# Attention slots of an encoder block: the products with V ahead of the scores of step s+2

**Profiler page.** How to read it: one execution, slowest core, us unless ns; L and a number is a source line. 1 busy time by engine, 2 the same in 40 slices (tenths; PEclk the granted TensorE clock), 3 DMA queues, 4 the chain that set the end, 5 groups by cost and what they waited for, 6 DMA issues and landing times.

```text
span 3295.9 us, 61262 instructions; the slowest of 8 cores (3279.1 to 3295.9 us)
## 1 busy us (share of the span) xinstructions
PE 2911.0 (88%) x18917; PEld 1119.4 (34%) x19216; DVE 1702.5 (52%) x2654; ACT 2479.2 (75%) x2946; POOL 484.0 (15%) x347
## 2 busy tenths in 40 slices
PE   3888884999999989988899999889999999899888
PEld 2555541333333333323333333233333333233233
DVE  3455542333333348888876113477761323777743
ACT  1555554777777799987888888888888899888532
POOL 4554533334433100000000000000000000000000
PEclk8888887999999999999999999999999999999889
DMA  8343315444444344423233113133331411333444
GB/s 180 108 154 109 103 58 141 121 132 119 120 121 117 86 95 99 127 91 108 86 89 92 41 52 125 54 86 89 89 92 52 129 39 59 90 88 92 124 123 138
DMA packets 150760, 330.91 MB, mean 100 GB/s; under 512 B 18928, under 2 KB 54000, under 8 KB 144240
## 3 DMA queue, kind: packets, MB, share of 16 engines
q1 hardware_dynamic: 135808, 287.65, 28.7%
q0 software_dynamic: 5424, 30.94, 5.9%
q10 hardware_dynamic: 9216, 8.39, 0.7%
HBM read 320.09 MB, written 59.77 MB: 115 GB/s over the span
## 4 chain that ended last, share of the span: by engine, by line
PE 67%; ACT 15%; issue 8%; DVE 6%; DMA 2%; ACTq 1%; POOL 0%; DVEq 0%; SPq 0%; POOLq 0%
PE ps L872 22%; PE ps L839 11%; ACT P L916 10%; PE ps L823 8%; PE ps L838 8%; PE ps L822 6%; PE ps L203 3%; PE ps L213 2%; DVE acc L993 2%; PE ps L173 2%; PE ps L883 2%; PE ps L226 1%; DVE xn L387 1%; ACT eb L955 1%; PE ps L225 1%
## 5 line engine op out<-in xcount | busy, mean ns | idle before, releaser
L916 ACT ACTIVATE P<-ps 128x1024 bf16<-128x1024 f32 x2048 | 1986.0, 1027 | 357.7 <-PE ps L823 220.5
L993 DVE TENSOR_TENSOR acc<-acc,P 128x512 f32<-128x512 f32 x1008 | 695.2, 690 | 220.0 <-ACT P L916 181.4
L838 PE MATMUL ps<-P,vb 64*128 64x512 bf16 x4096 | 615.4, 379 | 0.2 <-PE ps L838 0.2
L839 PE MATMUL ps<-P,VA 64*128 64x512 bf16 x4096 | 610.2, 378 | 0.0
L823 PE MATMUL ps<-qc,KA 64*128 64x512 bf16 x2048 | 397.8, 384 | 72.3 <-DMA qc<-q_scr 32.1
L822 PE MATMUL ps<-qc,kb 64*128 64x512 bf16 x2048 | 399.3, 385 | 65.4 <-ACT P L916 49.8
L872 PE MATMUL ps<-yT,W 128*128 128x512 bf16 x1541 | 399.5, 385 | 35.9 <-issue 9.5
L839 PEld LDWEIGHTS ps<-P,VA 64*128 64x128 bf16 x4096 | 204.5, 95 | 166.0 <-issue 8.0
L838 PEld LDWEIGHTS ps<-P,vb 64*128 64x128 bf16 x4096 | 210.7, 95 | 139.5 <-issue 9.5
L822 PEld LDWEIGHTS ps<-qc,kb 64*128 64x128 bf16 x2048 | 110.1, 93 | 407.5 <-issue 386.5
L872 PEld LDWEIGHTS ps<-yT,W 128*128 128x128 bf16 x1664 | 138.5, 98 | 292.3 <-issue 176.7
(11 more groups left out here) (143 smaller groups left out, 2540.5 us busy)
## 6 DMA issues: line engine op xcount, KB each, us to landing
W<-w_scr SPq DMA_DIRECT2D x336, 256.0 KB, 2.7
xf<-x_T SPq DMA_DIRECT2D x16, 2048.0 KB, 10.8
kxf<-x_T SPq DMA_DIRECT2D x16, 2048.0 KB, 10.7
kb<-k_scr SPq DMA_DIRECT2D x128, 256.0 KB, 3.2
vb<-v_scr SPq DMA_DIRECT2D x128, 256.0 KB, 3.7
w_scr<-w_all POOLq DMA_DIRECT2D x84, 256.0 KB, 4.3
g_scr<-gst ACTq DMA_DIRECT2D x64, 128.0 KB, 1.8
ktb<-tab_b SPq DMA_DIRECT2D x16, 512.0 KB, 11.8
```

The source lines that it names most:

```text
L838: return p.e.matmul(out, lhsT=f.vb[i % 4][r, (kt % 8) * 128:(kt % 8 + 1) * 128], rhs=rhs, start=start, stop=stop)
L839: return p.e.matmul(out, lhsT=g.VA[r, kt, 64 * m:64 * m + 128], rhs=rhs, start=start, stop=stop)
L916: a.e.activation(out=f.P[n % RP][:], in_=g.PS[n % 2][:], func=AF.Exp, scale=0.125).then_inc(f.a_p, 1)
L993: v.e.tensor_tensor(out=acc[:], in0=acc[:], in1=P[:, 0:512], op=ALU.add).then_inc(f.v_acc, 1)
```

**Timings so far.**

| | before |
|---|---|
| Time, three runs | 3293.4, 3294.9, 3496.8 us; median 3294.9 |
| Profiled execution, its own time | 3296.92 us |
| Its span, slowest core (6) | 3295.9 us |
| Spans of the cores | 3279.1 to 3295.9 us |
| TensorE matmul busy | 2911.0 us, 88% |
| ScalarE busy | 2479.2 us, 75% |
| VectorE busy | 1702.5 us, 52% |
| GpSimd busy | 484.0 us, 15% |
| Chain that ended last | PE 67%, ACT 15%, issue 8%, DVE 6%, DMA 2% |
| Granted TensorE clock, core 6 | 0.953 over the span, 0.99 to 1.00 from 800 to 3100 us |

**Task.**

```python
h = rms_norm(x, norm_mix)                       # x (2, 8192, 1024) float32
aq, ak, av, bq, bk, bv, ga, gb = split_cols(h @ w_in)
# A: 8 query heads of 64 on 2 key/value heads, q and k normed and rotated
sc = einsum('bkgqd,bksd->bkgqs', aq, ak) / 8
oa = einsum('bkgqs,bksd->bkgqd', softmax(sc), av)
# B: 4 heads, each with two 64-wide score maps on one 128-wide value head
p  = softmax(einsum('bhcqd,bhcsd->bhcqs', bq, bk) / 8)
ob = einsum('bhqs,bhse->bhqe', p[:, :, 0] - lam * p[:, :, 1], bv)
ob = rms_norm(ob, subln_b) * (1 - lambda_init)
y  = sig(ga) * (oa @ w_proj_a) + sig(gb) * (ob @ w_proj_b)
x  = x + y @ w_out
h  = rms_norm(x, norm_ffn)
x  = x + (silu(h @ w_gate_ffn) * (h @ w_up_ffn)) @ w_down_ffn
return rms_norm(x, norm_final)
```

**Patch.** In each slot the scores of step s+2 move from ahead of the products with V to behind them; the jobs and the single matmuls still stand last. No instruction is added or removed, and no wait is changed.

```diff
@@ att_tensor
     for s in range(s0, min(s1, NSLOT)):
-        if s + 2 < NSTEP:
-            scores_half(g, f, p, s + 2, 0)
-            scores_half(g, f, p, s + 2, 1).then_inc(f.p_s, 1)
 
 
         steps = PLAN.pv[s - s % 2]
...
                         ins.then_inc(f.p_pv, len(steps))
                     else:
                         ins.then_inc(f.p_h, 1)
+        if s + 2 < NSTEP:
+            scores_half(g, f, p, s + 2, 0)
+            scores_half(g, f, p, s + 2, 1).then_inc(f.p_s, 1)
         for it, m in PLAN.jobs[s]:
             job_waits(g, f, p, it, m)
```

**Estimate beforehand.** The prediction took TensorE as the limit in the attention slots, with its work nearly without gaps. It put the sum of its three small terms at about zero, 3294.9 + 3 = 3298 us, range 3272 to 3325 us.

**Outcome.** About level: a run takes 0.34% less time than it did.

The changed kernel takes 3283.2 us (median of 20 runs) against 3295.6 us before (20 runs): the ratio of the undisturbed runs is 0.9966, 95% interval [0.9952, 0.9981], about 11 us faster. The profiled execution took 3282.53 us; its slowest core, 7, spans 3281.4 us, at a granted clock of 0.956.

A forecast was written before the change was run, and what follows sets the result against it.

The forecast's parts named there:

- Between two scores there stand the same jobs, and the products with V of one slot later: Attention slots: normally the same four matmuls with V, so distances from scores to scores and exponential to scores stay unchanged.
- The products with V never wait on the newest exponential in either order: Attention slots: neither the old nor the new order makes products with V wait for the newest exponential.
- The third term: At 32 chunk boundaries slot 4's double products slip ahead of waiting scores, gaining up to 0.4 us each, 13 us.
- The second term: B chunks: jobs held by VectorE are reached up to 0.43 us sooner, wait longer; 5 to 13 us, mostly taken back.
- The first term: Jobs right behind scores, 0.22 us instead of 0.43 to 0.53; 12.5 us issue stalls, 79 places, may go or grow.
- The strongest way to the other side: Scores-to-jobs switch dearer than V-to-jobs by 0.07 us in 1,024 even slots: 3365 us; slower by over 2%, chance 0.06.
- The sum: Whole kernel: the small terms together come to about zero, 3294.9 + 3 = 3298 us.

**Why the time fell by 11 us where 3 us more were forecast.**

**The main cause.** The gain is made where one chunk of 64 steps ends and the next begins. Turning the order in slots 0 to 5 of each chunk alone gave 0.9957 [0.9945, 0.9969] of the time before, the full change 0.9966; turning it in slots 6 to 63 alone gave 3299.6 us, no gain. The 31 edges (from the first scores of a chunk to those of its tenth step) became 17.1 us shorter in sum. Two changes of the order make it up.

- The old chunk's end (slots 0 and 1). The products with V of slot 0 run ahead of scores that wait, and the old chunk's last products stand ahead of a pair of scores: on the edge read here they come 1.08 us behind slot 0's scores for 1.73. ScalarE's logarithms and VectorE's copies, for which they are the last operand, start sooner. With slots 0 and 1 turned alone the edges became 11.2 us shorter in sum, and the time was 0.9962 of that before.
- The new chunk's start (slots 4 and 5). The first eight products, whose operands are there, no longer stand behind scores that wait for an exponential: PE's 1.04 us of idle time there became 0.16 us. Taken by itself this gave 5.6 us at the edges with slot 4 alone and 2.7 us with slots 4 and 5; between slots 0 to 5 and slots 0 and 1 it is 6.0 us.

**A part of it comes by way of the clock.** With the order turned at the edges, TensorE's granted clock was higher in most of these kernels. The mean over cores and undisturbed runs was 0.9560 before (16 runs; 0.9562 in 8 more), 0.9571 with the full change (14 runs), 0.9586 with slots 0 to 5 turned (6 runs), 0.9581 with slots 0 and 1 (3 runs), 0.9578 with slot 4 (6 runs) and 0.9560 with slots 4 and 5 (2 runs). In the profiled executions the edges spent 31.3 us at clock 0.5 before, 18.8 us with the full change, 14.2 us with slots 0 to 5, 21.0 us with slots 0 and 1 and 30.7 us with slots 4 and 5. From the difference between cores of one execution, 0.45 us of edge for each us at clock 0.5, an estimate is that 5.6 of the full change's 17.1 us, 7.6 of the 17.2 us with slots 0 to 5 and 4.6 of the 11.2 us with slots 0 and 1 went with the clock. Without that share slots 0 and 1 are worth some 6.6 us, slots 4 and 5 some 2.4 us, and both some 9.6 us: the parts then nearly add. That the clock fell less often because the waits at the edges are shorter is likely, but no run here separates the two; a wait of 1.65 us at one place was followed by a fall on one core and by none on another.

TensorE and ScalarE took their work in the order of their queues in the rows read here, and that is what the edge turns on. ScalarE idled 1.08 us ahead of a logarithm while the scores for its next exponential, started 1.25 us before that logarithm, were there. The Trainium skill, TensorE: Matmul & The Clock Gate, section "Step-by-step: what each phase is for", says that "the MATMULs themselves stay in program order" and that only weight loads are pulled ahead. The trace agrees: eight matmuls with finished operands stood behind a pair of scores for 1.04 us and were not run.

**"Between two scores there stand the same jobs, and the products with V of one slot later": held.** In the settled part of an A chunk nothing moved: in an early one the lead over the kernel before was 1.10 us at step 8 and 1.09 us at step 64, and inside of all A chunks the sum is -1.5 us.

**"The products with V never wait on the newest exponential in either order": held**, and it is the reason for the gain at the edges, where the scores do wait on it.

**The third term, that the first products of a chunk slip in front of scores that wait, "up to 0.4 us each, 13 us": the right mechanism, but sized at about twice its worth, and the larger part of the edge was given nothing.** This is the step that failed. The new chunk's first products in front of the waiting scores, turned alone, gave 5.6 us at the edges (slot 4) and 2.7 us (slots 4 and 5), not 13. What the prediction left out is the old chunk's end: it didn't follow the last products to what waits for them, the logarithms, the copies, the eviction behind the copies, and through those the next exponential. Slots 0 and 1, which it didn't name, gave 11.2 us by themselves, a part of it by the clock, which it didn't name either. That its 13 us lie near the 17.1 us of all edges is luck: a term too large stood in for one that was missing.

**The second term, jobs that wait longer for VectorE in B chunks, 5 to 13 us: held in kind, and in size as far as can be told.** PE's waits of jobs for VectorE's running sum went from 8.0 us in 8 places to 14.7 us in 25, on a core with all records, and to 15.0 us in 25 with the inside alone turned, and were 7.4 us in 8 with the edges alone turned. The inside of B chunks became 5.8 us longer. In the thirteenth chunk, a B chunk that holds the first projections as jobs, it took 74.7 us for 72.7, and 72.7 us in every kernel with the old order inside. With the inside alone turned the B chunks lost only 1.4 us in sum, though, so the 5.8 us is good to a few microseconds, and whether the loss was "mostly taken back" stays open.

**The first term, 12.5 us of issue stalls that may go or grow: there was no such thing.** On the core that the page shows, 299 matmul records were missing, 268 of them of jobs and most of those the first of a group; each of these leaves a gap of 0.16 us that no engine had. The counts of the page tell: 18,917 matmuls beside 19,216 weight loads. Before the change, cores with all records have no such row. The term's other figures were misread too: the jobs came 0.75 us after the start of the scores, not 0.43 to 0.53 us after their release, and now come 0.31 us after it.

**The strongest way to the other side, a dearer switch from scores to full-height jobs: it isn't dearer.** From the start of the last matmul of one kind to the first of the next, the median is 308 ns from products with V to jobs before and 309 ns from scores to jobs after; back from jobs it is 312 ns to scores before and 312 ns to products with V after. (0.07 us in 1,024 slots is 72 us, which on 3294.9 us gives 3367 us and not 3365.)

**The sum failed too.** As written it had 13 us of gain against 5 to 13 us of loss, the loss "mostly taken back", and stalls that could go either way. That comes to a gain, and it was closed at 3 us of loss with no term for the difference. The measured parts are 17.1 us of gain at the edges less 4.3 us inside (5.8 less 1.5), 12.7 us in the attention steps, beside about 11 us by the ratio of the times. The time lay inside of 3272 to 3325 us, but it fell where a small rise was forecast.

**What to carry to other kernels.**

When two blocks of an in-order queue are swapped in a loop, the settled loop is often only turned in phase and gains nothing; look at the iterations where a block is missing, doubled or last, for the swap changes there what stands behind a wait. Follow the last block before such an edge to everything that waits for it on the other engines: here the old chunk's last products, which came 0.65 us sooner on the edge that was read, were worth more (11.2 us at the edges with slots 0 and 1 alone) than the filled wait (5.6 us with slot 4 alone). Compare the granted clock as well before a gain is put down to the order: of two cores with the same instructions, one took 16.97 us for an edge, with a fall of the clock, and one 15.34 us. If the inside loses by the swap, make it at the edge alone: that kernel was 17.0 us shorter in the attention steps where the full change was 12.7 us shorter, though the measured ratios, 0.9957 and 0.9966, overlap in their intervals.

**What the runs showed of the hardware that was not expected.**

On two of the eight cores of each profiled execution, 299 of 19,216 matmul records were missing, and the gaps were booked as 0.16 us of idle time with "issue" or a finished producer as releaser. A pair of matmuls on 64 rows followed by one on 128 rows, or the reverse, costs 308 to 312 ns from start to start where two on 128 rows are 216 ns apart; it doesn't matter which of the 64-row kinds it is. The granted TensorE clock fell to 0.5 at chunk edges, where PE had idled, on some cores and not on others of one execution; 1 us more at that level went with some 0.45 us more time.
